# When the last four key/value blocks are stored, and when the decode states' scalars are computed and their tiles begun

**Trace summary.** One profiled execution on the slowest core, in us unless ns is written; L12 is line 12 of the kernel. 1 busy time (PEld: TensorE's weight loads), 2 busy tenths in 40 slices (PEclk: granted clock), 3 DMA queues, 4 the chain that ended last, 5 costly groups with the idle time before them and its releaser, 6 DMA issues.

```text
span 1722.1 us, 22688 instructions
## 1 busy us (share of the span) xinstructions
PE 1698.7 (99%) x8122; PEld 1298.6 (75%) x8122; DVE 967.5 (56%) x1924; ACT 588.4 (34%) x1441; POOL 520.6 (30%) x551
## 2 busy tenths in 40 slices
PE   9999999998999999999999999999999999999998
PEld 5577765887888888844458888888888888889643
DVE  0455554785667656563653653366436744566775
ACT  1421234554555333352331223431333134533312
POOL 0152200633232002242003552136413643122640
PEclk9999999999999999999999999999999999999999
DMA  8413654856656334460121241236224673845333
GB/s 276 140 62 92 132 109 81 256 153 154 207 179 192 102 92 135 126 223 37 59 112 41 66 133 52 94 95 170 86 83 121 175 214 109 293 154 163 126 111 111
DMA packets 306542, 229.02 MB, mean 133 GB/s; under 512 B 165119, under 2 KB 263455, under 8 KB 306038
## 3 DMA queue, kind: packets, MB, share of 16 engines
q1 hardware_dynamic: 220024, 197.66, 37.7%
q10 hardware_dynamic: 86406, 29.91, 6.8%
HBM read 178.46 MB, written 55.94 MB: 136 GB/s over the span
## 4 chain that ended last, share of the span: by engine, by line
PE 90%; DVE 4%; issue 3%; POOL 2%; ACT 1%; ACTq 0%; DMA 0%; SPq 0%; DVEq 0%; POOLq 0%
PE PS L3863 51%; PE PS L2680 13%; PE PS L625 4%; PE PS L2216 3%; PE PS L309 3%; PE PS L414 3%; PE PS L2254 2%; PE PS L2227 2%; PE PS L2251 2%; PE PS L1024 1%; PE PS L1017 1%; PE PS L637 1%; DVE WK L788 1%; PE PS L1014 0%; PE PS L2781 0%
## 5 line engine op out<-in xcount | busy, mean ns | idle before, releaser
L3863 PE MATMUL PS<-HT,RING 128*128 128x258 f32 (+2 forms) x1776 | 443.7, 382 | 1.2 <-issue 1.2
L3863 PEld LDWEIGHTS PS<-HT,RING 128*128 128x128 f32 x1776 | 329.3, 190 | 49.8 <-issue 5.7
L3941 ACT ACTIVATE BIG<-PS 128x256 f32<-128x256 f32 (+2 forms) x140 | 53.8, 384 | 409.6 <-PE PS L3863 405.3
L3863 PE MATMUL PS<-BIG,RING 128*128 128x258 f32 (+1 forms) x656 | 159.1, 381 | 0.0
L3863 PEld LDWEIGHTS PS<-BIG,RING 128*128 128x128 f32 x656 | 123.3, 190 | 18.1 <-issue 0.2
L3863 PE MATMUL PS<-BIG,WK 128*128 128x258 f32 (+1 forms) x448 | 113.5, 384 | 1.3 <-DVE BIG L3327 1.3
L3863 PE MATMUL PS<-HT,CST 128*128 128x256 f32 (+2 forms) x432 | 109.9, 382 | 0.1
L2680 PE MATMUL PS<-BIG 128*128 128x512 f32 x232 | 106.5, 597 | 0.5 <-DVE BIG L4046 0.5
L3863 PEld LDWEIGHTS PS<-BIG,WK 128*128 128x128 f32 x448 | 82.6, 190 | 16.2 <-issue 4.7
L3863 PEld LDWEIGHTS PS<-HT,CST 128*128 128x128 f32 x432 | 79.8, 190 | 11.6 <-DVE BIG L4040 0.9
L625 PE MATMUL PS<-WK,RING 128*128 128x344 f32 x288 | 84.1, 453 | 0.0
(11 more groups left out here) (497 smaller groups left out, 3209.6 us busy)
## 6 DMA issues: line engine op xcount, KB each, us to landing
RING<-in_w_in_a SPq DMA_DIRECT2D x14, 1024.0 KB, 6.6
WK<-in_cache_mem_kv SPq DMA_DIRECT2D x56, 256.0 KB, 5.6
RING<-in_w_kv_b SPq DMA_DIRECT2D x12, 1024.0 KB, 5.2
RING<-in_w_in_b SPq DMA_DIRECT2D x12, 1024.0 KB, 5.4
WK<-in_cache_win SPq DMA_DIRECT2D x40, 256.0 KB, 5.5
window_key_value_rows<-WK ACTq DMA_DIRECT2D x148, 64.0 KB, 2.2
RING<-in_w_mkv SPq DMA_DIRECT2D x16, 512.0 KB, 4.7
BIG<-in_x_prompt SPq DMA_DIRECT2D x16, 512.0 KB, 3.1
```

The source lines that it names most:

```text
L3863: last = nc.tensor.matmul(PS[:, bank, 0:mid - lo], weight_block(u // 2, s, k), h_block(layer_of(u), u % 2, t, k), start=(k == 0 and j not ...
L3941: nc.scalar.activation(part(u, n2 if j == 0 else n1, lo, mid), PS[:, banks(u)[0], 0:mid - lo], ACT.Copy).then_inc(sig("projections_copied" ...
```

**Starting point.**

- median of 3 runs: 1724.01 us
- profiled execution, its own time: 1724.01 us
- its span in the trace: 1722.1 us
- PE busy: 1698.7 us (99%)
- DVE, ACT, POOL busy: 967.5, 588.4, 520.6 us
- chain that ended last, by engine: PE 90%, DVE 4%, issue 3%, POOL 2%, ACT 1%

**Computes.**

```python
def _mlstm_chunk_step(carry, inp):                 # prompt: 8 chunks of 128 tokens, 4 heads
    C, n, m = carry
    ...
    sc = jnp.einsum('bhtd,bhsd->bhts', q, k) * jnp.exp(dmat - m_row[..., None])
    dec = jnp.exp(inter - m_row)
    num = jnp.einsum('bhts,bhsv->bhtv', sc, v) + dec[..., None] * jnp.einsum('bhvk,bhtk->bhtv', C, q)
    den = jnp.sum(sc, axis=-1) + dec * jnp.einsum('bhk,bhtk->bht', n, q)
    h = num / jnp.maximum(jnp.abs(den), jnp.exp(-m_row))[..., None]
    ...
    C_new = dc[..., None, None] * C + jnp.einsum('bhs,bhsv,bhsk->bhvk', ws, v, k)
```

**Patch.** Three things move. The last four blocks are stored right after the other stores of stage 1, ahead of the small `conv_s` copy and of the weight loads of `o0_0` and `o0_1`, where before they followed these. The scalars of the sample states are computed in three parts in units 6, 10 and 11 instead of six parts before unit 0 and in units 2 to 6, with ScalarE's exponential at unit 8 instead of 1, and SyncE sends them and loads the first three states at n = 19 instead of 14. The early states' units start at 16 and are all two apart.

```diff
@@ stage1_sp
             load_qkv(sp, 3, range(3))
-            for n in squares_of_burst(3)[:-4]:
+            for n in squares_of_burst(3):
                 store_squares(sp, n)
             sp.dma_start(o["conv_s"][0, :, 0:2, :], a["state_conv"][0, :, 1:3, :]).then_inc(s_out.sem, 16)
@@ stage2_sp
-                if n == 14:
+                if n == 19:
                     pair_scalars_sp(sp)
                     sp.wait_ge(sig("states_saved").sem, 128)
                     for i in range(3):
                         pair_load(sp, i)
@@ stage2_act
-                if n == 1:
+                if n == 8:
                     pair_scalars_act(act)
@@ stage2_dve
             dve.wait_ge(step.sem, step.n)
-            pair_scalars_dve(dve, 0)
             dve.wait_ge(sig("conv_saved").sem, 48)
...
-                    if 2 <= n <= 6:
-                        pair_scalars_dve(dve, n - 1)
+                    if n in (6, 10, 11):
+                        pair_scalars_dve(dve, (6, 10, 11).index(n))
...
-        EARLY_AT = (17, 19, 21, 23, 25, 27, 29, 30)
+        EARLY_AT = (16, 18, 20, 22, 24, 26, 28, 30)
@@ gates_sp
             sp.wait_ge(job_done.sem, done("v3_1"))
             for name in ("o0_0", "o0_1"):
                 load_item(sp, name)
-            for n in squares_of_burst(3)[-4:]:
-                store_squares(sp, n)
             sp.wait_ge(sig("sample_gates_ready").sem, 2)
-            for n in range(len(SQUARES) - 4, len(SQUARES)):
-                sp.wait_ge(*square_stored(n))
             sp.dma_start(sg_d.rearrange("x h b -> h x b"), SM[0:H, 344:360].rearrange("h (x b) -> h x b", x=2))\
@@ pair_scalars_dve: parts 1 and 2 become part 1, parts 3, 4 and 5 become part 2
                 do(nc.vector.scalar_tensor_tensor(out=col(11), in0=col(9), scalar=col(5), in1=col(10), op0=ALU.mult,
                                                   op1=ALU.add))
-            elif part == 2:
                 do(nc.vector.scalar_tensor_tensor(out=col(12), in0=col(11), scalar=-1.0, in1=col(7), op0=ALU.mult,
                                                   op1=ALU.max))
                 do(nc.vector.tensor_tensor(col(12), col(11), col(12), ALU.max))
-            elif part == 3:
+            else:
                 do(nc.vector.reciprocal(col(12), col(12)))
...
-            elif part == 4:
                 do(nc.vector.tensor_scalar(WK32, k, col(6), None, ALU.mult))
-            else:
                 nc.vector.scalar_tensor_tensor(out=NN32, in0=SN, scalar=col(5), in1=WK32,
                                                op0=ALU.mult, op1=ALU.add).then_inc(sig("pair_scalars").up(), 1)
```

**Predicted.** The prediction took TensorE to bound both places, with the early states limiting stage 2's second half. It summed 1724 + 11 (stores) + 2 (early states), scalars even, to 1737 us, range 1730 to 1744 us.

**Effect.** Slower: a run takes 1.3% more time than it did.

The kernel after takes 1746.15 us (median of 4, 1744.46 to 1747.39) against 1723.35 us for the kernel before: slower by 22.8 us, ratio 1.0133 (95% interval 1.0115 to 1.015). The prediction of 1737 us had the direction, but the time lies outside its range of 1730 to 1744.

What follows compares the result with a forecast made beforehand.

Steps and rivals of the forecast that it cites:

- The term of 11 us: End of stage 1: sixteen stores ahead on the SyncE queue delay the weight loads, so TensorE stands 9.8 to 13.2 us.
- The scalars were called even: Stage 2: scalars leave the first units, worth at most 1 us, but return as bigger lumps in units 6, 10, 11.
- The early states would cost 2 us: Stage 2, second half: chunk 5's broadcast queues later, first state about 4 us late; allowing for overlap, 2 us lost.
- the prediction's 3 us for an earlier start of the states: Stage 2, second half: early states limit it, so starting them one unit sooner would give 3 us back.

**Why the prediction was wrong.**

The main cause of the slowdown is the order on the SyncE queue: four blocks stored by sixteen DMAs ahead of the weight loads that TensorE needs next. With this alone changed the kernel took 1738.57 us against 1723.97, ratio 1.0083, 14.6 of the 22.8 us; with this alone taken back, the whole change took 1733.0 us against 1726.57, and its ratio fell from 1.0133 to 1.0033. The second cause is where VectorE computes the sample states' scalars; with that taken back it took 1737.01 us against 1726.57, the ratio fell to 1.0065, and the loop of stage 2, from unit 0 to unit 31, from 109.6 to 99.4 us (100.8 before the change). A unit is taken to start where ScalarE begins to scale its output, and the step to a unit is the time since the start of the unit ahead of it.

- **The stores delay the weights.** The prediction had the loads 10.6 to 14.0 us later and TensorE idle for 9.8 to 13.2 us, and took 11. The profile after shows the loads issued 12.8 us later by the stamps, 11.6 us if the 1.2 us by which that trace was late already is taken off, and an idle time of 10.69 us. The wait was forecast rightly. What comes after such a wait was left out: the granted clock was 0.53 and the first six matmuls took 3.69 us instead of 2.00, so unit 0 came 12.45 us later. With the stores alone moved it was 13.8 us, as the low clock lasted longer there. The term of 11 us was too small by 1.5 to 3 us.

- **The scalars were called even: this is the step that failed.** The prediction held that they leave the first units (worth 1 us) and come back as bigger parts in units 6, 10 and 11, at no net cost. Their placement cost 10.2 us in the trace. Units 2 to 5 did get 1.1 us shorter. But the part in unit 6, which had taken 1.3 us before unit 0 with GpSimd idle, took 4.3 us beside GpSimd's sums: a 32x1 operation took 0.45 to 0.76 us instead of 0.15. The step to unit 6 took 7.05 us instead of 2.95, and the two steps behind it 3.30 and 4.16. TensorE had been idle for 4.03 us until 339.64 us, and from 341.0 to 344.3 its granted clock was 0.50; 3.3 us at half speed lose 1.65 us by my estimate, about what these two steps have over 2.95 us each. With GpSimd's sums moved away from this unit the operations took 0.15 us, the step 4.63 us and the two steps behind it 2.95 us each, TensorE was idle for 1.60 us and its clock stayed full, and the stretch from unit 0 to unit 31 got 3.9 us shorter. So the length of the part was set by GpSimd and not by the chain of operations alone. The part in unit 10 ran beside GpSimd too (step 5.28 us). By unit 15 the three parts had cost 6.4 us against the kernel with the scalars put back (6.75 against before). The other 3.85 us came at unit 16 and behind it: the scalars were ready only in unit 11, and were sent when unit 16 was 1.4 us nearer than with the scalars put back. The wait of TensorE there was 5.45 us instead of 3.29, and only behind the longer one did its clock fall (0.52 for 4 us, against 1.00).

  The Trainium skill, "SBUF — State Buffer", section "Who interferes with whom", says that VectorE and GpSimd share a pair of ports under an exclusive lock, that a VectorE instruction with two SBUF inputs contends with a GpSimd instruction that reads SBUF, and that one with at most one SBUF input outside the two-port modes does not. The traces agree: beside GpSimd a 32x1 `tensor_tensor` took 0.65 us, ending 0.01 us behind a GpSimd instruction, while the 32x1 `tensor_scalar` next to it, with one tensor input, took 0.14.

- **The early states would cost 2 us.** The prediction had the first state 4 us late, because GpSimd's first product waits behind its mask of the rows of chunk 5 (units 20 to 23), and the mask behind a broadcast queued after the scalars and three state loads. This mechanism was found: counted from unit 15, the first state was scaled 3.9 us later than before. ScalarE waited 6.75 us at unit 16; with the broadcast issued first it waited 1.70 us, and the stretch from unit 0 to unit 31 was 5.0 us shorter. The net of 2 us from unit 15 on was measured too (59.71 against 57.72 us), but that it fits is in part luck: with the scalars computed in their old place the same states and the same queue order made that part 1.9 us shorter than before (55.86), in spite of a wait of 4.59 us. So in that trace the states' new units, with what they wait for on the queue, gave a little time back, and the late scalars took 3.85 us. With the broadcast issued first that part was 4.5 us shorter than before the change (53.19), which fits the prediction's 3 us for an earlier start of the states.

- **The sum.** 11 + 0 + 2 = 13 us was forecast, 22.8 measured. In the trace it is 12.45 for the stores, 10.2 for the scalars and -1.5 for the states and their place on the queue, together 21.2 us of a span longer by 21.3. The -1.5 is rough: with the stores alone moved, stage 2 has the code of the kernel before and took 102.6 us instead of 100.8, so one trace gives that stretch only to about 2 us, and against 102.6 the figure is -3.2. By the times the stores alone were worth about 14 us and the rest 8.2; the split between the two is sure to some 3 us only, as executions of one of these kernels differ by 2 to 8 us.

**What to carry to other kernels.**

A DMA queue is a program: before moving work forward on it, look at what it now stands in front of and at how much room that had. Here the weights had 0.8 us to spare, and 16 stores of 64 KB each cost 0.66 us or more of issue apiece. Small VectorE operations are not free in any gap: price a part by what GpSimd does at that moment, and take its duration from a row beside a busy GpSimd, not from one beside an idle one. And where two engines wait for one queue's deliveries, issue first what the next engine in line needs first: issuing the broadcast ahead of the scalars and state loads was worth 5 us, by one number changed.

**What the runs showed of the hardware.**

- Three idle stretches of TensorE were paid twice in the kernel after, for behind them it ran at or near the lower of its two clocks (1.2 of 2.4 GHz). After 10.69 us idle, six matmuls took 3.69 us instead of 2.00 at a granted clock of 0.53; after 4.03 us idle in unit 6, 3.3 us passed at 0.50, beginning more than 1 us after it had resumed; after 5.45 us idle at unit 16, 4 us passed at 0.52. Others were paid once: behind 1.60 us idle (GpSimd's sums moved away from unit 6) and behind 3.29 us idle (the scalars in their old place) the clock was 1.00. With the stores alone moved, the clock was still 0.61 between 286.5 and 289.4 us, where in the kernel after it was full from 286.5 on, so the price of the same wait differed by more than 1 us between executions.
- VectorE's smallest operations suffer most beside GpSimd, in proportion: 0.15 us became 0.65, while two accumulating products over 32x256 went from 0.41 to 0.95 us each, and a `tensor_scalar` over 32x256 from 0.33 us (GpSimd idle) to 0.80 (GpSimd busy, in the kernel before). With the stores alone moved, the same `tensor_scalar` took 0.35 us though GpSimd was busy, so it is not slowed every time.
